# Dilated attention steps re-spaced, row scales taken out of queries and keys, first-stage combinations moved up

### Which function is being tuned?

```python
# layer 1: differential attention
q = apply_rope(rms_norm(q.reshape(B, S, 2 * H, D), q_gain), cos, sin)   # k the same
a = p[:, :, 0] - lam * p[:, :, 1]            # the "combination" of two softmaxes
# layer 2: dilated attention, three groups (window, dilation)
DIL_GROUPS = ((128, 1), (512, 4), (2048, 16))
h = rms_norm(x, gain)                        # row scale 1/sqrt(mean(x*x) + EPS)
q = h @ w_q; k = h_kv @ w_k; v = h_kv @ w_v  # for each group, 16 heads of 64
q = apply_rope(rms_norm(q_heads, q_gain), cos, sin)                     # k the same
# rms_norm of a head divides by sqrt(mean(q*q) + EPS), so a row scale in front of q or k cancels but for EPS
# per head: masked softmax over the keys of the groups, times the values
```

### What does the change do?

- In the dilated layer the steps of a half go to hooks 34 to 44 and 70 to 80, two in three half tiles, and the values of a head pair to the third hook after its second step. In the first half, the values of groups 1 and 2 are multiplied last, and the queries and keys of group 2 before them.
- Queries and keys of that layer leave PSUM without the row scale; instead, EPS of their head normalisation is multiplied by the row's mean square (plus EPS). The 16 small products that split the row scale by position are gone; the row sums go through a DRAM buffer by five DMAs of GpSimd, which forms the row scale (for the values) and EPS terms itself.
- In the first layer the combination stands one slot earlier, in the slot of its exponentials, behind the maxima and ahead of the squares' reduction and the rotation.

```diff
@@ -130,6 +130,7 @@
         nw = sb("nw", [P, 4, 16])
         rst = sb("rst", [P, 8])
         rsp = sb("rsp", [P, T])
+        msp = sb("msp", [P, 2, T])
         rqk = sb("rqk", [P, 2, T, 8])
         mx = sb("mx", [P, 8])
         power = sb("power", [P, 1])
@@ -172,7 +173,7 @@
                 tiles.append((4, 512, [(kxn(w, k0, 4, n0, 512), 0, 512)]))
         def wide_tile(w, k0):
             tiles.append((2, 1024, [(kxn(w, k0, 2, 0, 1024), 0, 1024)]))
-        B_ORDER = ([("q", 0), ("k", 0), ("v", 0), ("q", 1), ("k", 1), ("v", 1), ("q", 2), ("k", 2), ("v", 2)],
+        B_ORDER = ([("q", 0), ("k", 0), ("v", 0), ("q", 1), ("k", 1), ("q", 2), ("k", 2), ("v", 1), ("v", 2)],
                    [("q", 0), ("k", 0), ("q", 1), ("k", 1), ("v", 0), ("q", 2), ("k", 2), ("v", 1), ("v", 2)])
         units = [("a", 0, i) for i in range(2)] + [("b", g, i) for i in range(2) for g in range(G3)]
         def unit_weights(u):
@@ -256,6 +257,7 @@
         mem2 = work[:, p_at - 2 * 2 * 512 - 2 * 4 * S:p_at - 2 * 2 * 512].rearrange("p (t d) -> p t d", t=T)
         k2s, v2s = (qk_raw[0], sq), (roped, qk_raw[1])
         mem_keys = [nc.dram_tensor(f"mem_keys{l}", [P, KD * S], F32, kind="Internal").ap() for l in range(L2)]
+        sums = nc.dram_tensor("sums", [T * P], F32, kind="Internal").ap()
         mem_values = [nc.dram_tensor(f"mem_values{l}", [P, T * D], F32, kind="Internal").ap() for l in range(L2)]
         heads_in = take(6 + 2 * G3, 64)
         gbc = heads_in[:, 0:2 + 2 * G3]
@@ -315,9 +317,9 @@
         def heads(ap, d=64):
             return ap.rearrange("p (h d) -> p h d", d=d)
 
-        def settle(eng, ins, name, *key):
-
-            ins.then_inc(*mark(name, key))
+        def settle(eng, ins, name, *key, by=1):
+
+            ins.then_inc(*mark(name, key, by))
             eng.wait_ge(*at(*key))
 
 
@@ -340,9 +342,9 @@
         A_UNITS, A_MEM, A_OUT = 12, 20, 24
         turned_at = {}
         B_PRODUCTS, B_MEM, B_OUT = 36, 44, 48
-        B_STEPS = (38, 70)
-        B_TURNS = {9: (0, 0, 0), 13: (0, 0, 1), 21: (0, 1, 0), 25: (0, 1, 1), 33: (0, 2, 0), 37: (0, 2, 1),
-                   46: (1, 0, 0), 49: (1, 0, 1), 53: (1, 1, 0), 57: (1, 1, 1), 65: (1, 2, 0), 69: (1, 2, 1)}
+        B_SCORES = ((34, 35, 37, 38, 40, 41, 43, 44), (70, 71, 73, 74, 76, 77, 79, 80))
+        B_TURNS = {9: (0, 0, 0), 13: (0, 0, 1), 21: (0, 1, 0), 25: (0, 1, 1), 29: (0, 2, 0), 33: (0, 2, 1),
+                   45: (1, 0, 0), 49: (1, 0, 1), 53: (1, 1, 0), 57: (1, 1, 1), 65: (1, 2, 0), 69: (1, 2, 1)}
         B_MEM_TURNS = {61: 0, 63: 1}
         last_turn = {}
 
@@ -351,9 +353,10 @@
 
         def b_steps(hook):
 
-            half = int(hook >= B_STEPS[1])
-            i = hook - B_STEPS[half]
-            return half, i if 0 <= i < 8 else None, (i - 4) // 2 if i in (4, 6, 8, 10) else None, i - 2 if 2 <= i < 10 else None
+            half = int(hook >= B_SCORES[1][0])
+            at_ = B_SCORES[half]
+            values = [at_[2 * p + 1] + 3 for p in range(4)]
+            return [half] + [x.index(y) if y in x else None for x, y in ((at_, hook), (values, hook), (at_, hook - 2))]
 
         def by_position(ap):
             return ap.rearrange("p (r a) -> p a r", r=4)
@@ -637,20 +640,6 @@
                     turned_at["mem 2", n] = c.tu
                     turn(mem2[:, :, n * 512:(n + 1) * 512], 4, lambda g: [("mem scaled 2",)])
 
-            def split_scales():
-
-                pe.wait_ge(*at("rs", 2))
-                u = turned_at["scales"] = c.tu
-                pe.wait_ge(*at("T free", u - 2))
-                pick = ident[:].rearrange("p (a r) -> p r a", r=4)
-                for t in range(T):
-                    for e in range(2):
-                        for b in range(T):
-                            q0 = 64 * e + 32 * b
-                            ins = pe.matmul(ps[q0:q0 + 32, TB + u % 2, t:t + 1], pick[:, 2 * t + e], rst[:, b:b + 1], start=True, stop=True)
-                ins.then_inc(*mark("transposed", ("T", u)))
-                c.tu += 1
-
             def up_chunk(turned=None, early=None, slot=None, n=0, mid=None):
 
 
@@ -751,8 +740,6 @@
                 tile(hT[0] if kind == "q" else hT[1], 4 * (n % 2), ACCB, n % 2 == 0, n % 2 == 1,
                      tx[2] if n < 2 else tkv[0] if n < 4 else None, free, (lambda: turn_kv(1)) if n == 1 else None, in_tile)
                 c.ch += n % 2
-                if n == 1:
-                    split_scales()
                 b_hook(2 * n + 1)
             for n in range(B_PRODUCTS, B_PRODUCTS + 4, 2):
                 up_chunk(turned_at["mem 2", 0] if n == B_PRODUCTS else None, None, lambda n_: b_hook(2 * n_ + 1), n, lambda n_: b_hook(2 * n_))
@@ -1105,16 +1092,15 @@
 
                 if n < B_PRODUCTS:
                     half, kind, g = b_chunk(n)
-                    rs = rsp, ("T free", turned_at["scales"])
                     if kind == "v":
                         if half and g == 0:
                             act.wait_ge(*at("b av", 0, 3))
-                        out_of_acc(CP, lambda tt: b_v[g][:, tt, :], rs)
+                        out_of_acc(CP, lambda tt: b_v[g][:, tt, :], (rsp, ("rsp",)))
                         for tt in range(T):
                             same[("b v", half, g, tt)] = ("acc free", c.ch - 1, tt)
                         return
                     i, s = NA + G3 * half + g, int(kind == "k")
-                    out_of_acc(CP, lambda tt: qk_raw[s][:, tt, :], rs)
+                    out_of_acc(CP, lambda tt: qk_raw[s][:, tt, :])
                     for tt in range(T):
                         act.wait_ge(*at("acc free", c.ch - 1, tt))
                         act.wait_ge(*(at("sq read", i, 0) if s else at("sq read", i - 1, 1)))
@@ -1289,9 +1275,6 @@
                 b_hook(2 * n)
                 if n == 1:
                     turn(KD, hT[1], lambda k: gcol("kv", k), 0, True)
-                    u = turned_at["scales"]
-                    act.wait_ge(*at("T", u))
-                    sc.activation(rsp[:], ps[:, TB + u % 2, 0:T], CP).then_inc(*mark("turned_a", ("T free", u)))
                 if n % 2 and n < B_MEM:
                     b_products(n)
                 b_hook(2 * n + 1)
@@ -1527,14 +1510,11 @@
                 o = 2 * (v % 2)
                 rsqrt(rst[:, o:o + T], st[:, 0:T], T, 1.0 / D, "rs", v)
 
-            def begin(v, rms_early=False):
+            def begin(v):
 
                 x_half(v, 1)
-                if rms_early:
-                    row_rms(v)
-                tick()
-                if not rms_early:
-                    row_rms(v)
+                tick()
+                row_rms(v)
 
             def heads_rms(i, s):
                 for t in range(T):
@@ -1758,9 +1738,6 @@
                 if n == A_UNITS - 1:
                     c.tu = turned_at["mem"]
                     turn(4, hT[0], lambda k: gcol("mem0", k))
-                for i in range(NA):
-                    if 0 <= n - A_FROM[i] - 4 < 4:
-                        combine_a(i, n - A_FROM[i] - 4)
                 if n == A_OUT - 1:
                     c.ch = turned_at["A chunks"] - 1
                     add_chunk(1, 0, n - 1)
@@ -1768,6 +1745,9 @@
                 for i in range(NA):
                     if 0 <= n - A_FROM[i] - 2 < 4:
                         maxes(i, n - A_FROM[i] - 2)
+                for i in range(NA):
+                    if 0 <= n - A_FROM[i] - 3 < 4:
+                        combine_a(i, n - A_FROM[i] - 3)
                 if n < A_UNITS and n % 6 in (1, 3):
                     heads_rms(n // 6, n % 6 // 2)
                 if n < A_UNITS and n % 6 in (2, 4):
@@ -1800,7 +1780,8 @@
 
             for n in range(B_OUT):
                 if n == 0:
-                    begin(2)
+                    x_half(2, 1)
+                    tick()
                     turn(KD, hT[1], lambda k: gcol("kv", k), 0, True)
                 elif n == B_OUT - 1:
                     c.ch = turned_at["B chunks"] - 1
@@ -2088,7 +2069,12 @@
                 if i:
                     pool.wait_ge(*at("rope", i - 1, s))
                 rr = rqk[:, s].rearrange("p t h -> p (t h)")
-                settle(pool, g_.tensor_scalar(rr, st[:, 24:40], 1.0 / 64, EPS, ALU.mult, ALU.add), "mean_squares", "mean sq", i, s)
+                if i < NA:
+                    ins = g_.tensor_scalar(rr, st[:, 24:40], 1.0 / 64, EPS, ALU.mult, ALU.add)
+                else:
+                    for t in range(T):
+                        ins = g_.tensor_scalar(rqk[:, s, t], st[:, 24 + 8 * t:32 + 8 * t], 1.0 / 64, msp[:, 1, t:t + 1], ALU.mult, ALU.add)
+                settle(pool, ins, "mean_squares", "mean sq", i, s)
                 g_.tensor_tensor(rr, rr, power[:].to_broadcast([P, 16]), ALU.pow).then_inc(*mark("head_scales", ("rqk", i, s)))
 
             def b_shares(half, i):
@@ -2108,6 +2094,18 @@
             for k in range(2):
                 pool.wait_ge(*at("mem values", 0, k))
```

(12 more changed lines are left out.)

### What did one profiled run look like?

One profiled execution on the slowest core, in us unless ns is written; L12 is line 12 of the kernel. 1 busy time (PEld: TensorE's weight loads), 2 busy tenths in 40 slices (PEclk: granted clock), 3 DMA queues, 4 the chain that ended last, 5 costly groups with the idle time before them and its releaser, 6 DMA issues.

```text
span 1793.8 us, 22861 instructions
## 1 busy us (share of the span) xinstructions
PE 1745.2 (97%) x9365; PEld 1480.7 (83%) x9365; DVE 1104.1 (62%) x1291; ACT 893.6 (50%) x1041; POOL 165.2 (9%) x122
## 2 busy tenths in 40 slices
PE   8989999999989999999999999999999999999997
PEld 6787999978867888999988878888888887888886
DVE  7867655587666754655555776465555667565554
ACT  6564544465555553544455445444445544654442
POOL 1100000011272141000012000100003000000000
PEclk9999999999999999999999999999999999999999
DMA  8435555545523525555564555355555456446551
GB/s 292 164 109 201 184 187 189 188 143 187 187 71 128 177 95 188 166 195 188 187 215 154 186 211 188 118 188 188 188 187 177 161 189 230 144 131 209 188 188 70
DMA packets 160631, 311.07 MB, mean 173 GB/s; under 512 B 5691, under 2 KB 53312, under 8 KB 159760
## 3 DMA queue, kind: packets, MB, share of 16 engines
q1 hardware_dynamic: 158512, 299.33, 50.0%
q0 software_dynamic: 2016, 10.29, 1.5%
HBM read 304.35 MB, written 5.24 MB: 173 GB/s over the span
## 4 chain that ended last, share of the span: by engine, by line
PE 86%; DVE 7%; ACT 4%; issue 2%; DMA 1%; SPq 0%; DVEq 0%; ACTq 0%
PE ps L454 23%; PE ps L456 22%; PE ps L455 22%; PE ps L673 4%; PE ps L674 4%; PE ps L675 4%; PE ps L417 4%; DVE wlo L1465 2%; ACT whi L970 2%; DVE work L1613 1%; PE ps L889 1%; PE ps L905 1%; ACT work L1067 1%; DVE hT_lo L1492 1%; DMA raw<-in_a_w_qkv 1%
## 5 line engine op out<-in xcount | busy, mean ns | idle before, releaser
L1465 DVE TENSOR_TENSOR wlo<-raw,whi 128x2048 fp32r<-128x2048 f32 x279 | 642.7, 2307 | 448.1 <-ACT whi L970 438.9
L454 PE MATMUL ps<-whi,hT_hi 128*128 128x512 f32 x1936 | 765.4, 395 | 7.2 <-DVE hT_lo L1492 2.5
L456 PE MATMUL ps<-whi,hT_lo 128*128 128x512 f32 x1936 | 752.8, 389 | 0.0
L455 PE MATMUL ps<-wlo,hT_hi 128*128 128x512 f32 x1936 | 751.9, 388 | 0.0
L970 ACT ACTIVATE whi<-raw 128x2048 fp32r<-128x2048 f32 x279 | 533.7, 1914 | 364.4 <-PE ps L456 311.7
L454 PEld LDWEIGHTS ps<-whi,hT_hi 128*128 128x128 f32 x1936 | 364.8, 188 | 84.6 <-issue 9.3
L456 PEld LDWEIGHTS ps<-whi,hT_lo 128*128 128x128 f32 x1936 | 364.4, 188 | 76.4
L455 PEld LDWEIGHTS ps<-wlo,hT_hi 128*128 128x128 f32 x1936 | 365.1, 189 | 70.4
L673 PE MATMUL ps<-hT_hi,whi 128*128 128x256 f32 x640 | 183.6, 287 | 0.0
L674 PE MATMUL ps<-hT_lo,whi 128*128 128x256 f32 x640 | 182.1, 285 | 0.0
L675 PE MATMUL ps<-hT_hi,wlo 128*128 128x256 f32 x640 | 182.0, 284 | 0.0
(11 more groups left out here) (200 smaller groups left out, 1086.6 us busy)
## 6 DMA issues: line engine op xcount, KB each, us to landing
raw<-in_w_in SPq DMA_DIRECT2D x46, 1024.0 KB, 5.2
raw<-in_w SPq DMA_DIRECT2D x88, 512.0 KB, 4.6
raw<-in_m_w_up SPq DMA_DIRECT2D x32, 1024.0 KB, 5.3
raw<-in_m_w_down SPq DMA_DIRECT2D x32, 1024.0 KB, 4.8
raw<-in_kv_w SPq DMA_DIRECT2D x24, 1024.0 KB, 5.2
raw<-in_w SPq DMA_DIRECT2D x22, 1024.0 KB, 4.8
raw<-in_b_w_q SPq DMA_DIRECT2D x12, 1024.0 KB, 5.1
raw<-in_a_w_qkv SPq DMA_DIRECT2D x11, 1024.0 KB, 6.3
```

The source lines that it names most:

```text
L454: pe.matmul(acc, xh, wh, start=start and k == 0, stop=False)
L455: pe.matmul(acc, xh, wl, start=False, stop=False)
L456: ins = pe.matmul(acc, xl, wh, start=False, stop=stop and k == kc - 1)
L1465: vec.tensor_tensor(wlo[:, m % SPLIT, :], raw[:, m % RAW, :], whi[:, m % SPLIT, :], ALU.subtract).then_inc(*mark("lo_ready", ("lo", m)))
```

### How fast was the old version?

| what | value |
|---|---|
| median time | 1793.17 us |
| profiled execution: its own time, its span | 1795.79 us, 1793.8 us |
| PE busy | 1745.2 us, 97% of the span |
| DVE, ACT, POOL busy | 1104.1, 893.6, 165.2 us |
| mean granted clock | 0.991 |
| granted clock in 60 to 110, 500 to 520, 540 to 580 us | 0.93, 0.83, 0.91 |
| two mask products of one dilated step on PE (L593) | 0.55 us |
| PE's 16 row-scale products and the pause behind them (L650, 383.47 us) | 0.42 and 1.05 us |
| a DMA of 512 KB to 1 MB of weights, from issue to landing | 4.6 to 6.3 us |

### Did it help?

The edit saved 0.61% of the run time.

The changed kernel takes 1782.41 us (median of 4 runs, 1781.65 to 1785.45) beside 1793.31 us of the kernel before: a ratio of 0.9939, with a 95% interval of 0.9926 to 0.9951, or 10.9 us faster. Its profiled execution took 1785.45 us with a span of 1783.7 us; the granted clock rose from 0.991 to 0.995.

What follows compares the result with a forecast made beforehand. The prediction took PE to bound the kernel almost everywhere, the change acting where it doesn't. Gains of 8 + 5 + 4.5 + 1.5 = 19 us, less some 2 us for new collisions, gave 1776 us, range 1764 to 1788.

Steps and rivals of the forecast that it cites:

- First half of the heads: Dilated layer, hooks 33 to 49: spreading steps over twelve hooks takes back half of 16 us beyond PE's own work, 8 us.
- Second half: Dilated layer's later steps: PE's 4.0 us wait for the values' low part and a lower clock after it, 5 us back.
- extra for a lower clock behind the wait: Dilated layer's later steps: PE pays a lower clock after its 4.0 us wait; both together give 5 us back.
- First layer: PE waits 5.6 us for combinations; placed ahead of the rotation, most of that goes: 4.5 us gained.
- Row scale: Dilated layer's queries and keys: removing the row-scale products and their pause gives 1.5 us.
- The prediction's rival: GpSimd's two moves take some 20 us each, DVE is held, PE stands about 25 us; near 1800 us; slower: 0.08.
- 2 for collisions: Whole kernel: some 2 us subtracted from the summed gains for new collisions.
- The schedule's two terms: Dilated layer's re-timed steps: 8 us from the first half and 5 us from the second.

### Why the change gained, and where the prediction held

The main cause is the re-timing of the dilated steps. The new order of chunks and the new hooks alone, in the kernel before, took 1781.4 us (11.9 us less than before), and the changed kernel with the old order and hooks put back took 1794.9 us. The two other parts together moved nothing that the times show: that kernel's ratio to the kernel before is 1.0008 (0.9998 to 1.0017).

*First half of the heads: 8 us forecast, about 9 us measured, for a partly different reason.* The slack was read rightly: PE's own work added up to 74 us in a stretch of 90 us (tiles 17 to 24), and after the change the stretch is 80.1 us. The prediction credited above all the spread of the steps over more half tiles. The runs say otherwise. With this half's eight steps again in eight half tiles, but from hook 34, only some 1.9 us were lost (1784.3 us; the loss lies within the spread of the changed kernel's runs, and the starts of tiles 9 to 25 show about the same). With them in eight half tiles from the old hook 38, and the new order of chunks in place, 9.2 us were lost (1791.6 us). So some 7 us come from the earlier start and about 2 us from the spread; the spread at the old start wasn't tried. That the forecast's 8 us came out so near is in part luck.

What the old place cost is seen in the loop of maxima, exponentials and tile splits on DVE and ACT. Each pair of steps stood there beside the squares or the rotation of the next half's queries and keys. With the steps from hook 38 four passes of the loop, each from one tile split to the next, took 59.3 us, where PE needs some 12.4 us for such a tile, 49.6 for four (an estimate from the pieces of its chain). With the eight steps from hook 34 the first pass holds two steps and nothing between them (10.8 us), and one rotation pass fewer is met. The new order of chunks gains nothing by itself (tiles 9 to 25 took 134.8 us with it and 134.7 without, both from hook 38); it makes the group-2 queries and keys ready in time for that start.

PE paid for the long passes twice. It stood 8.2 us, in two waits, for the values' output that ACT copies; in the changed kernel both waits are gone. And behind each wait it worked slowly: in the trace of the kernel before, weight products come 0.43 us apart there, for some 4 us, and 0.23 us elsewhere; 0.43 us belongs to the lower of the clock's two levels (1.2 and 2.4 GHz). The windows view (us, then busy us with counts of PE, PE's weight loads, DVE, ACT, POOL, then granted clock, DMA share, GB/s) has before:

```profile
500.00:520.00 20.00, 14.16 (x98) 11.08 (x97) 14.00 (x15) 8.06 (x18) 9.97 (x5) 0.83 0.21 66
...
540.00:560.00 20.00, 16.27 (x99) 13.22 (x96) 8.55 (x8) 11.25 (x18) 6.23 (x4) 0.83 0.17 54
```

At 0.83 these two stretches lost some 6.8 us of PE's work (an estimate, 0.17 of 40 us). Waits and clock together, 15 us, are about the 16 us that the stretch took beyond PE's own work. With the old schedule put back into the changed kernel the clock was 0.91 to 0.92 from 500 to 560 us, some 5 us by the same estimate. After the change it is 1.00 and 0.96 in the two stretches.

The same view of 465 to 560 us, before:

```profile
465.00:560.00 95.00, 85.43 (x543) 68.23 (x543) 57.56 (x56) 50.51 (x84) 45.52 (x24) 0.93 0.31 100
```

After:

```profile
465.00:560.00 95.00, 90.07 (x579) 73.06 (x583) 60.46 (x56) 52.86 (x86) 39.85 (x26) 0.98 0.40 130
```

With the first half's steps in eight half tiles from hook 38:

```profile
465.00:560.00 95.00, 85.96 (x546) 68.56 (x545) 52.87 (x49) 49.03 (x82) 40.68 (x26) 0.95 0.33 108
```

PE does 579 products in the window where it did 543, at a granted clock of 0.98 rather than 0.93. Over the whole span, PE's busy share only went from 97% to 98%, while 10.9 us were gained. The Trainium skill ("Trainium Kernel Development and Optimization", Performance Expectations) calls matmul busy time a bad metric of closeness to the roofline, and names the busy share of weight loads as a good one. This trace does not separate the two: in the window PE's busy time rose by 4.64 us and that of weight loads by 4.83 us (68.23 to 73.06 of 95 us), and over the whole span the share of weight loads stayed at 83%.

*Second half: 5 us forecast, 4.1 us measured.* Here the spread is the cause, as forecast. With this half's eight steps back in eight half tiles the changed kernel took 1786.5 us, and PE's 4.0 us wait on the values' low part was back. The forecast's extra for a lower clock behind the wait was seen in one execution only: 0.86 from 670 to 680 us in the trace of the kernel before, 1.00 from 640 to 690 us in that run.

*First layer: 4.5 us forecast, none measured. This step failed.* The step was that PE's 5.6 us wait for combinations mostly goes when they move ahead of the rotation. The wait changed its name instead. In slot 11 (counted from 0) DVE's work ahead of the next wait is the same sum in another order: PE no longer waits for the combination but for the low part of the memory's rows, which now stands behind the rotation (3.6 us where it waited 4.7). And a slot later the combination stands ahead of another such turn, and PE waits 2.5 us more: 6.1 us in all from 60 to 130 us, where it waited 4.7. DVE's timeline there (start, us, engine, line), after:

```profile
101.99 2.29 DVE L1448 TENSOR_TENSOR wlo<-raw,whi 128x2048 fp32r<-128x2048 f32 x1 [2.16 <-ACT whi L957]
...
104.67 0.55 DVE L1566 TENSOR_SCALAR work<-work 128x128 f32<-128x128 f32 x2
105.25 0.75 DVE L1570 SCALAR_TENSOR_TENSOR work<-work 128x128 f32<-128x128 f32 x2
105.92 1.65 DVE L1475 SCALAR_TENSOR_TENSOR hT_lo<-ps,gT,hT_hi 128x256 fp32r<-128x256 f32 x4
```

The turn (L1475) starts 3.9 us after the start of the tile split (L1448), with the combination (L1566, L1570) between. In the kernel before it starts 2.2 us after it, with the combination behind:

```profile
102.28 2.29 DVE L1465 TENSOR_TENSOR wlo<-raw,whi 128x2048 fp32r<-128x2048 f32 x1 [3.04 <-ACT whi L970]
104.48 1.65 DVE L1492 SCALAR_TENSOR_TENSOR hT_lo<-ps,gT,hT_hi 128x256 fp32r<-128x256 f32 x4
```

In the traces the stretch of six tiles around it took 55.0 to 56.8 us with the combinations moved up and 54.8 to 55.0 us without. The times show no more than 0.3 us: the changed kernel took 1782.4 us, and 1782.1 us with the combinations alone put back.

*Row scale: 1.5 us forecast, none measured. This step failed too.* The step was that PE's 16 row-scale products and the pause behind them come off in full. The credit itself was there: the dilated layer's second tile took 9.4 us after the change and 11.1 us before. It was given back in the fifth tile, 7.7 us against 6.2. The prediction's rival, that GpSimd's small moves hold DVE at the first query's rotation, is what happened, in a smaller size: it supposed some 20 us for each of two moves and a time near 1800 us. GpSimd's timeline after the change:

```profile
378.72 0.74 POOL L2099 DMA_DIRECT2D sums<-st  x1 [214.78 <-ACT work L1013]
388.20 2.09 POOL L2103 DMA_DIRECT2D msp<-sums  x4 [8.74 <-DMA sums<-st]
395.06 0.19 POOL L2106 TENSOR_SCALAR msp<-msp 128x2 f32<-128x2 f32 x1 [4.77 <-DMA msp<-sums]
...
398.06 2.90 POOL L2078 TENSOR_TENSOR rqk<-rqk,power 128x16 f32<-128x16 f32 x1
```

And DVE's waits in 380 to 425 us:

```profile
DVE work L1542 <- POOL rqk L2078: 6.7, 2, 5.1
```

The store of 1 KB took 9.2 us to land and the loads behind it about 5. The head scales came at 401 us, DVE stood 6.7 us in its rotations, and one weight tile came late to PE (a wait of 1.1 us at 405 us); the tiles prepared ahead absorbed the rest. Two kernels that differ in the row scale alone, both with the new schedule, took 1782.1 us with the change and 1781.4 us without. The Trainium skill ("DMA: Bandwidth & Descriptors", Rules for kernel authors) advises to issue a DMA early and wait on its semaphore late. Here the first query's head scale waits for the moves at once, and the trace shows the wait. The same page (Anatomy of one DMA) gives a fixed cost of about 2.0 us for a DMA of GpSimd; this trace shows 9.2 us for the store beside the weight stream, and the measurement decides here.

*The sum.* It was 8 + 5 + 4.5 + 1.5, less 2 for collisions: 17 us, or 1776 us. The schedule's two terms came out at about their size, and the other two at nothing: 10.9 us, or 1782.4 us. Put back one half at a time the schedule's terms lose 9.2 and 4.1 us, put back together 12.5, and alone in the kernel before they gain 11.9. The 2 us for collisions have a match in size, not tried by itself: PE's waits on GpSimd's shares rose from 1.4 to 3.6 us, and to 3.8 with the schedule alone.

What stays open: the execution traced of the kernel before spent 1.5 us more in one tile of each half (tiles 23 and 39) than that with the old schedule in the changed kernel. The granted clock was lower there: 0.83 against 0.91 from 540 to 560 us, 0.86 against 1.00 from 670 to 680 us. That points to the single execution rather than to the row scale: of 27 other executions of the kernel before, the two with a mean granted clock of 0.991, as in this one, took 1796.1 and 1796.8 us, and the others (0.993 to 0.995) 1792.4 to 1795.0 us. Why the clock fell further in those isn't shown.

### What carries over to other kernels?

Where side work shares in-order engines with the preparation of PE's tiles, add up one pass of their loop and compare it with PE's own time for the tile: what a pass takes beyond that becomes a wait of PE, here with a lower clock behind it, and it may matter more beside which other work a step stands than how many steps stand in a tile. When a wait names a producer, ask what stands behind it on that producer's engine and is wanted in the same slot: moving one piece up pushes the other down, and the wait only changes its name. A small round trip through DRAM cost its latency here, not its bytes (9.2 us for a store of 1 KB, 5 for the loads behind it), so what waits for it should come well after it.

### What did the runs show of the hardware?

A store of 1 KB from 256 separate elements took 9.2 us to land, beside a weight stream of 159 GB/s (385 to 420 us), longer than the 5.2 to 6.2 us of the 1 MB weight tiles there (medians of two groups, 375 to 425 us). Right behind PE's waits of 4.4 and 3.7 us in the first half's steps its weight products came 0.43 us apart, elsewhere 0.23 us. GpSimd's power of 16 elements a partition took 2.9 us at 398 us.
